# Expert rows, two norms and the second block's projections: one inversion for both roots, the final norm's vector on GpSimd, and three projection groups begun token tile by token tile

### What does this kernel compute?

```python
x = x + moe(...)                       # two gated expert rows per token
x = rms_norm(x, final_norm_g)          # end of first_block
# second_block
h = rms_norm_2(x, g_mix[l]) * (1.0 + scale1) + shift1
proj = h @ w_in[l]
q_a, lat, k_r, iq, ik, iw, q_b, k_b, v_b, f_b = jnp.split(proj, split_at, axis=-1)
```

### What was edited?

Both roots of a tile now come from two sums at once. With `g` the final norm's vector, the squares of `h` and of `h*g` are summed side by side; the second mean is formed from the two, and one reciprocal and one square root of two columns give both. `h*g` is made by DVE for tile 0 and by GpSimd for tiles 1 to 3, and GpSimd also writes the normed `h` back. PE turns tiles 0 and 1, then multiplies the three first projection groups (`iq` 0, `iq` 1, `ik`) for one token tile at a time, 128 columns wide, into banks 0 to 2, between the turns of the later tiles; the turns use banks 4 to 7 in alternation. `project_stage` then leaves out the products of those three groups.

```diff
-def project_stage(S, name, chunks, wring, lanes, n_banks):
+def project_stage(S, name, chunks, wring, lanes, n_banks, begun=()):
...
-                    for k in range(KD):
+                    for k in range(KD if i >= len(begun) else 0):
...
-                    last.then_inc(summed.sem, 1)
+                    if i >= len(begun):
+                        last.then_inc(summed.sem, 1)
...
-                    eng.wait_ge(summed.sem, summed.at(i + 1))
+                    if i >= len(begun):
+                        eng.wait_ge(summed.sem, summed.at(i + 1 - len(begun)))
...
+                def gain(t):
+                    pool.wait_ge(joined.sem, joined.at(2 * t + 2))
+                    nc.gpsimd.tensor_tensor(rows[t][:, 1, :], h[:, t, :], final_gain, ALU.mult).then_inc(gained_pool.sem, 1)
+
+                def restore(t):
+                    pool.wait_ge(roots.sem, roots.at(t + 1))
+                    wait_gained(pool, t)
+                    nc.gpsimd.tensor_tensor(h[:, t, :], rows[t][:, 1, :], r[:, t, 0:1].broadcast_to([P, D]), ALU.mult).then_inc(restored.sem, 1)
...
+                def invert(t):
+
+                    mean, scaled_mean = ss[:, t, 0:1], ss[:, t, 1:2]
+                    dve.wait_ge(squares.sem, squares.at(2 * t + 2))
+                    nc.vector.tensor_scalar(mean, mean, 1.0 / D, EPS, ALU.mult, ALU.add).then_inc(own.sem, 1)
+                    nc.vector.tensor_scalar(scaled_mean, scaled_mean, 1.0 / D, None, ALU.mult).then_inc(own.sem, 1)
+                    dve.wait_ge(own.sem, own.at(3 * t + 2))
+                    nc.vector.scalar_tensor_tensor(scaled_mean, mean, EPS, scaled_mean, ALU.mult, ALU.add).then_inc(own.sem, 1)
+                    dve.wait_ge(own.sem, own.at(3 * t + 3))
+                    nc.vector.reciprocal(ss[:, t, :], ss[:, t, :]).then_inc(inverse.sem, 1)
...
+                join(0, 0)
+                join(0, 1)
+                gain_first()
+                join(1, 0)
+                invert(0)
+                join(1, 1)
+                join(2, 0)
+                join(2, 1)
+                place(dve, 0, 1, shifted)
+                join(3, 0)
+                join(3, 1)
+                invert(1)
+                invert(2)
+                place(dve, 1, 1, shifted)
+                invert(3)
+                place(dve, 2, 1, shifted)
+                place(dve, 3, 1, shifted)
...
+                def normalise(t):
+                    act.wait_ge(inverse.sem, inverse.at(t + 1))
+                    nc.scalar.activation(r[:, t, :], ss[:, t, :], ACT.Sqrt).then_inc(roots.sem, 1)
+                    act.wait_ge(roots.sem, roots.at(t + 1))
+                    nc.scalar.activation(xn[:, t, :], rows[t][:, 1, :], ACT.Copy, scale=r[:, t, 1:2]).then_inc(normed.sem, 1)
...
+                def begin(t):
+                    for half in range(2):
+                        pe.wait_ge(placed[half].sem, placed[half].at(t + 1))
+                    for i, (c, m) in enumerate(begun):
+                        if t == 0:
+                            pieces_loaded = S.sig(f"p_loaded{c}")
+                            pe.wait_ge(pieces_loaded.sem, pieces_loaded.at(16 * len(pieces(chunks[c][0]))))
+                        for k in range(KD):
+                            nc.tensor.matmul(ps[i][:, t * P:(t + 1) * P], wring[c][:, k, m * P:(m + 1) * P],
+                                             xT[:, k, t * P:(t + 1) * P], start=(k == 0), stop=(k == KD - 1))
+
+                turn(0)
+                turn(1)
+                begin(0)
+                turn(2)
+                begin(1)
+                turn(3)
+                begin(2)
+                begin(3)
...
+                begun = [(0, 0), (0, 1), (1, 0)]
+                second_norm_stage(S, R, M, rows, final_gain, mix, ahead, chunks, ring, begun)
...
-                project_stage(S, "proj2", chunks, ring, [(2, [angles, rotation]), (2, [gate_log, latent]), (2, [scores]), (2, [search]), (2, [forget_sums])], 3)
+                project_stage(S, "proj2", chunks, ring, [(2, [angles, rotation]), (2, [gate_log, latent]), (2, [scores]), (2, [search]), (2, [forget_sums])], 3, begun)
```

More of the change, by code:

```diff
@@ L386, in _ @@
                 for c in range(NW, len(chunks)):
-                    sp.wait_ge(summed.sem, summed.at(ends[c - NW]))
+                    if ends[c - NW] > len(begun):
+                        sp.wait_ge(summed.sem, summed.at(ends[c - NW] - len(begun)))
                     load_chunk(S, sp, wring, c, chunks[c][0])
@@ L453, in project_stage @@
             loaded[b].base += loads_to(max([c for c in range(len(chunks)) if c % NW == b], default=-1))
-        summed.base += len(groups)
+        summed.base += len(groups) - len(begun)
         for who in count:
@@ L2083, in routing, with second_norm_stage @@
     return R
-def second_norm_stage(S, R, M, rows, final_gain, xn, ahead):
+def second_norm_stage(S, R, M, rows, final_gain, xn, ahead, chunks, wring, begun):
     nc, h, xT, ps = S.nc, S.h, S.xT, S.ps
@@ L2091, in second_norm_stage @@
     joined = S.sig("c_own")
-    got, squares, own, inverse, roots, ready = (S.sig("w_" + x) for x in ("got", "squares", "own", "inverse", "roots", "ready"))
-    n_squares, n_own, n_inverse, n_roots, normed, turned = (
-        S.sig("n_" + x) for x in ("squares", "own", "inverse", "roots", "normed", "turned"))
+    got, squares, own, inverse, roots, gained = (S.sig("w_" + x) for x in ("got", "squares", "own", "inverse", "roots", "ready"))
+    gained_pool, normed, turned, restored = (S.sig("n_" + x) for x in ("own", "normed", "turned", "inverse"))
+    placed = [S.sig("n_squares"), S.sig("n_roots")]
     with ExitStack() as st:
@@ L2097, in second_norm_stage, with turn_bank, wait_gained @@
         r = S.sb("second_r", [P, TT, 2], F32, st)
+        def turn_bank(t, half):
+            return ps[4 + 2 * (t % 2) + half]
+        def wait_gained(eng, t):
+            if t:
+                eng.wait_ge(gained_pool.sem, gained_pool.at(t))
+            else:
+                eng.wait_ge(gained.sem, gained.at(1))
         def place(eng, t, half, op):
@@ L2102, in place @@
                 k = 4 * half + kk
-                op(xT[:, k, t * P:(t + 1) * P], ps[2 * t + half][:, kk * P:(kk + 1) * P], M.gain1[:, k:k + 1], M.col[:, k:k + 1])
+                ins = op(xT[:, k, t * P:(t + 1) * P], turn_bank(t, half)[:, kk * P:(kk + 1) * P], M.gain1[:, k:k + 1], M.col[:, k:k + 1])
+            ins.then_inc(placed[half].sem, 1)
         with nc.Block("second_norm") as block:
@@ L2120, in _ @@
+                pool.wait_ge(got.sem, got.at(16))
+                for t in range(1, TT):
+                    gain(t)
+                for t in range(TT):
+                    restore(t)
             @block.vector
             def _(dve):
[L2122 to L2141, removed]
@@ L2143, in shifted, with join @@
-                def shifted(dst, src, gain, shift):
[L2144 to L2156, removed]
+                def join(t, c):
+                    if c == 0:
+                        dve.wait_ge(arrived[t].sem, arrived[t].at(32))
+                    else:
+                        dve.wait_ge(joined.sem, joined.at(2 * t + 1))
+                    nc.vector.scalar_tensor_tensor(h[:, t, :], rows[t][:, c, :], R.gates[:, t, c:c + 1], h[:, t, :], ALU.mult,
+                                                   ALU.add).then_inc(joined.sem, 1)
@@ new lines, in gain_first @@
+                def gain_first():
+                    dve.wait_ge(joined.sem, joined.at(2))
+                    dve.wait_ge(got.sem, got.at(16))
+                    nc.vector.tensor_tensor(rows[0][:, 1, :], h[:, 0, :], final_gain, ALU.mult).then_inc(gained.sem, 1)
+                def invert(t):
[7 more added lines that the diff above has]
+                    nc.vector.reciprocal(ss[:, t, :], ss[:, t, :]).then_inc(inverse.sem, 1)
@@ new lines, in shifted @@
+                def shifted(dst, src, gain, shift):
+                    return nc.vector.tensor_scalar(dst, src, gain, shift, ALU.mult, ALU.add)
+                join(0, 0)
[11 more added lines that the diff above has]
+                invert(2)
@@ L2158, in _, with square @@
+                place(dve, 1, 1, shifted)
+                invert(3)
+                place(dve, 2, 1, shifted)
+                place(dve, 3, 1, shifted)
             @block.scalar
             def _(act):
[L2160 to L2165, removed]
+                def square(t):
+                    act.wait_ge(joined.sem, joined.at(2 * t + 2))
+                    nc.scalar.activation(xn[:, t, :], h[:, t, :], ACT.Square, accum_out=ss[:, t, 0:1]).then_inc(squares.sem, 1)
@@ L2167, in normalise, with square_gained @@
+                def square_gained(t):
+                    wait_gained(act, t)
+                    nc.scalar.activation(rows[t][:, 0, :], rows[t][:, 1, :], ACT.Square, accum_out=ss[:, t, 1:2]).then_inc(squares.sem, 1)
                 def normalise(t):
-                    act.wait_ge(n_roots.sem, n_roots.at(t + 1))
```

(44 more changed lines are left out.)

### What did one profiled run look like?

How to read it: one execution, slowest core, us unless ns; L and a number is a source line. 1 busy time by engine, 2 the same in 40 slices (tenths; PEclk the granted TensorE clock), 3 DMA queues, 4 the chain that set the end, 5 groups by cost and what they waited for, 6 DMA issues and landing times. The chain is left out here.

```text
span 4359.8 us, 45503 instructions
## 1 busy us (share of the span) xinstructions
PE 3776.8 (87%) x17106; PEld 2506.1 (57%) x17106; DVE 1707.1 (39%) x3683; ACT 628.1 (14%) x1566; POOL 1097.7 (25%) x1162
## 2 busy tenths in 40 slices
PE   7989999998989999999999997998766767766676
PEld 3455777744747888888999993475322223222222
DVE  2052231013730000000000004748778776877655
ACT  1121000013520000000000003143211111111011
POOL 0010000001400000000000000004567777777775
PEclk9989999999989999999999998988888888888888
DMA  3143675230019888898777754026899999999998
GB/s 113 48 153 123 237 251 191 98 135 0 20 63 277 307 295 304 306 312 294 259 254 256 246 203 138 30 97 243 339 353 388 418 416 420 415 418 418 412 420 355
DMA packets 546999, 1092.57 MB, mean 251 GB/s; under 512 B 37497, under 2 KB 333830, under 8 KB 546742
## 3 DMA queue, kind: packets, MB, share of 16 engines
q1 hardware_dynamic: 393674, 539.66, 36.5%
q0 software_dynamic: 150768, 546.25, 31.2%
q10 hardware_dynamic: 2428, 5.03, 0.3%
HBM read 1069.55 MB, written 21.30 MB: 250 GB/s over the span
## 5 line engine op out<-in xcount | busy, mean ns | idle before, releaser
L3213 PE MATMUL banks<-peer_ring,consts 128*128 128x512 f32 x1512 | 843.7, 719 | 375.3 <-DMA peer_ring<-in_peer_v_dram,peer_expert 375.3
L3213 PEld LDWEIGHTS banks<-peer_ring,consts 128*128 128x128 f32 x1512 | 337.8, 231 | 876.2 <-DMA peer_ring<-in_peer_v_dram,peer_expert 468.0
L3412 DVE SCALAR_TENSOR_TENSOR peer_ring<-peer_ring,banks 128x1024 f32<-128x1024 f32 x512 | 594.1, 1218 | 254.0 <-DMA peer_ring<-in_peer_u_dram,peer_expert 253.0
L3117 POOL DMA_INDIRECT peer_ring<-in_peer_u_dram,peer_expert x512 | 484.9, 947 | 552.2 <-POOLq L2744 346.9
L3117 POOL DMA_INDIRECT peer_ring<-in_peer_v_dram,peer_expert x512 | 488.7, 955 | 182.7 <-issue 139.8
L2013 DVE TENSOR_TENSOR experts_hid<-experts_gs,banks 128x128 f32<-128x128 f32 (+1 forms) x224 | 66.7, 298 | 1175.9 <-ACT experts_gs L1983 1175.9
L1890 PEld LDWEIGHTS banks<-rows_xt,experts_wg 128*128 128x128 f32 x3584 | 446.9, 192 | 45.6 <-issue 45.4
L1890 PE MATMUL banks<-rows_xt,experts_wg 128*128 128x128 f32 (+1 forms) x3584 | 462.3, 282 | 11.8 <-DMA experts_wu<-in_moe_w_up_dram 9.7
L1890 PE MATMUL banks<-rows_xt,experts_wu 128*128 128x128 f32 (+1 forms) x3584 | 460.9, 282 | 0.0
L1890 PEld LDWEIGHTS banks<-rows_xt,experts_wu 128*128 128x128 f32 x3584 | 440.7, 192 | 0.0
L405 PE MATMUL banks<-xT,proj_w 128*128 128x512 f32 (+1 forms) x720 | 319.9, 602 | 8.1 <-PEq L3563 4.6
(11 more groups left out here) (502 smaller groups left out, 3766.7 us busy)
## 6 DMA issues: line engine op xcount, KB each, us to landing
experts_wg<-in_moe_w_gate_dram SPq DMA_DIRECT2D x112, 1024.0 KB, 5.1
experts_wu<-in_moe_w_up_dram SPq DMA_DIRECT2D x112, 1024.0 KB, 7.6
experts_wd<-in_moe_w_down_dram SPq DMA_DIRECT2D x112, 1024.0 KB, 8.0
ada_w<-in_w_ada_dram SPq DMA_DIRECT2D x12, 2048.0 KB, 8.0
ffn_wg<-in_ffn_w_gate_dram SPq DMA_DIRECT2D x22, 1024.0 KB, 7.8
ffn_wu<-in_ffn_w_up_dram SPq DMA_DIRECT2D x22, 1024.0 KB, 10.4
ffn_wd<-in_ffn_w_down_dram SPq DMA_DIRECT2D x22, 1024.0 KB, 11.8
y_rows<-blank SPq DMA_DIRECT2D x1, 12288.0 KB, 42.6
```

Of the source, the lines that this page charges most:

```text
L3117: pool.indirect_dma_start(out=ring[:, slot_of(kind, n, b), :], out_offset=None, in_=tables[kind == "value"], in_offset=bass.IndirectOffset ...
L3213: last = nc.tensor.matmul(ps[bank + hf][:, :], diag[:, n % 2 * B + b, :], ring[:, slot_of("value", n, b), hf * 512:(hf + 1) * 512], start= ...
L3412: nc.vector.scalar_tensor_tensor(row, row, 1.0, rows_at, ALU.mult, ALU.mult, accum_out=acts[:, t % 2, at:at + 1]).then_inc(dotted[q].sem, 1)
```

### What were the times without the change?

| what | us |
|---|---|
| time, median of 3 runs | 4361.31 |
| the profiled execution: span | 4359.8 |
| last expert row joined to the first product of the projection | 2641.0 to 2654.7 |
| PE busy in 2618 to 2656 | 9.17 of 38.00 |
| PE busy in 2656 to 2700 | 44.00 of 44.00 |
| PE busy in 2700 to 2760 | 60.00 of 60.00 |
| DVE busy in 2656 to 2700 | 17.23 of 44.00 |

### What did the forecast say?

Bound by the chain of joins, squares and roots up to the last placing, then TensorE alone from 2654.7 us. TensorE resuming 6.7 us later, despite groups ending 4.4 us earlier, plus some 2 us of clock: 8.7 us slower, 4370 us, range 4361 to 4377.

### Faster or slower?

The edit hardly moved the run time (+0.16%).

The changed kernel takes 4368.09 us (median of 20 runs, 4364.42 to 4373.53), the kernel before 4361.40 us (20 runs, 4355.18 to 4366.35): 6.7 us more, ratio 1.0016 with a 95% interval of 1.0010 to 1.0023, which is 4.4 to 10.0 us. The profiled executions span 4367.8 and 4359.8 us.

A forecast was written before the change was run, and what follows sets the result against it.

The forecast's parts named there:

- The end of the three projection groups: Last begun product in the norm's block, forecast near 2673 us against 2677.4 us before: 4.4 us gained.
- the first begun product: In the norm's block: both tiles turned and the first begun tile started at about 2644 us, last join ending near 2640.
- GpSimd's products lie beside the begun groups and cost nothing: In the norm's block: GpSimd's products were said to run beside TensorE's begun groups, at no cost in time.
- the size of the begun groups with the turns between them: 192 instructions of 128 columns at about 0.128 us, 24.6 us; 1.7 us for low clock, 2.6 us for turns.
- The idle time: TensorE's wait behind the begun groups, through angles (9.8 us) and group 0's copy: resuming at 2684 us, not 2677.3 us.
- The low clock behind it: In the projection, behind TensorE's wait: the clock, fallen in the idle time, costs some 2 us more.
- Nothing takes this up: After the rotation's product resumes 6.7 us late, TensorE is fully busy, so the delay is not won back.
- The strongest way to the other side: The angles or TensorE's later waits have unseen slack, leaving only the 4.4 us gained, 4357 us; faster by over 0.2% 0.10.
- The new norm was taken as the faster one: In the norm, the change was said to shorten the chain of joins, squares and roots up to the last placing.

### Why was the prediction right, and which of its steps missed?

Predicted was 4370 us, a sum of 8.7 us slower; measured were 6.7 us slower (4.4 to 10.0), 0.16%. The case that the prediction held most likely, slower by over 0.2% (chance 0.48), is not what the median shows; it lies in the one next to it, within 0.2% (0.42), and the interval of 0.10 to 0.23% reaches into both.

The main cause of the measured outcome is the one that the prediction named: VectorE's 9.8 us of work on the rotary angles stand at the start of the projection's block, ahead of the copy that frees the first bank. Before, they lay under 22.7 us of products; with those products moved into the norm's block nothing is left for TensorE meanwhile, and it stood idle for 10.97 us. With VectorE's part of the angles moved beside the begun products, and nothing else changed, the kernel took 4356.3 us, 11.8 us less than the changed kernel and 4.8 us less than the kernel before (1.7 to 9.6).

The steps one by one; times "behind the first join" count from VectorE's first join of expert rows in each trace.

- The end of the three projection groups was put 4.4 us earlier than before; it came 3.9 us earlier. That it is so near is luck, as two misses cancel. The first is the start: the first begun product was put about 18.0 us behind the first join (2644 us) and came at 22.1 us. The step that failed is "GpSimd's products lie beside the begun groups and cost nothing": they lie beside VectorE's joins, ahead of the begun groups, and two pairs of joins took 4.57 and 3.63 us instead of 2.6 while a one-column step took 2.27 us instead of 0.16. With these products cut to 8 of 1024 columns (a work left out) the first begun product started 16.9 us behind the first join and the kernel took 4361.45 us, 6.6 us less than the changed one. So a term put at nothing was worth about as much time as the whole measured loss, next to the wait for the angles. (The cut also takes away the waits for GpSimd's results, and the trace of that kernel is still 3.8 us behind the one of before where `kr`, the output named below, is copied out.)
- The other miss is the size of the begun groups with the turns between them: 24.6 + 1.7 + 2.6 = 28.9 us were forecast, and they took 25.4 us (2645.03 to 2670.43). At the full clock the products by tile took (5.52 + 10.88) / 144 = 0.114 us each. The forecast took the 0.128 us of products 144 columns wide for products 128 columns wide; scaled by the width it would have been 0.113 us, and 2.7 us less for the 192. This made good most of what the late start had cost.
- The idle time, forecast as 0.5 + 9.8 + 0.7 = 11.0 us, was 10.97 us.
- The low clock behind it was put at 2 us. The first two rotation products took 2.04 us instead of 1.02 and the first 16 products of 144 columns 3.92 us instead of 2.12. Together that is 2.8 us: 1.0 + 1.8.
- "Nothing takes this up" held in the projection: from 2700 to 2760 us TensorE was busy for all of 60 us in both kernels. The sum of the stage, -3.9 + 11.0 + 2.8 = 9.9 us, is what the traces show where ScalarE copies `kr` out, the first point from which both kernels do the same again: 10.0 us later behind the first join. From there to the end the two traces took 1665.1 us before and 1666.1 us after, so in them nothing was won back. The medians still differ by 6.7 us only. The interval holds 9.9, and the trace of after had reached its first join 3.1 us earlier than that of before, in code that the change does not touch; that single executions differ so much fits the gap, but which of 6.7 and 10 us is the change's true price stays open.
- The strongest way to the other side, 4357 us by the gain alone, needed slack under the angles. There was none for TensorE; about that time is reached when the angles are moved.
- The new norm was taken as the faster one. With no group begun early it was the slower: the block ended 33.9 us behind the first join instead of 28.7, and the kernel took 4368.1 us. With the old norm and only the begun groups it took 4369.3 us. Each part loses by itself, and together they lose no more than the second alone. GpSimd's products stand in the new norm's way here too: the second tile's normalise starts 19.1 us behind the first join with them, 14.0 us with them cut, and 16.3 us in the kernel before.

### What carries over to other kernels?

When work is moved ahead of the point where engines meet, ask what was hidden under it: here 22.7 us of products were the cover of 9.8 us of VectorE's angles, and the cover left while the angles stayed. Move the hidden work with its cover, which here turned 6.7 us of loss into 4.8 us of gain (1.7 to 9.6). Before elementwise work goes to GpSimd, look at what VectorE does in the same microseconds: here VectorE's instructions with two inputs in SBUF waited for it to end, and so did one with a single input of 512 columns.

### What did the runs show of the hardware?

GpSimd and VectorE did not share the time, they took turns. The kernel after, in the timeline, in the second inversion and the third:

```profile
2639.24 2.34 POOL L2135 TENSOR_TENSOR va<-h,ka 128x1024 f32<-128x1024 f32 x1 [2.48 <-DVE h L2155]
2639.32 2.27 DVE L2170 SCALAR_TENSOR_TENSOR second_ss<-second_ss 128x1 f32<-128x1 f32 x1
...
2643.39 1.89 POOL L2140 TENSOR_TENSOR h<-kb,second_r 128x1024 f32<-128x1024 f32 x1
...
2644.28 0.15 DVE L2167 TENSOR_SCALAR second_ss<-second_ss 128x1 f32<-128x1 f32 x1 [2.49 <-ACT vb L2203]
2644.36 0.14 DVE L2168 TENSOR_SCALAR second_ss<-second_ss 128x1 f32<-128x1 f32 x1
...
2644.53 0.76 DVE L2170 SCALAR_TENSOR_TENSOR second_ss<-second_ss 128x1 f32<-128x1 f32 x1
```

The one-column step ends at 2641.59, GpSimd's product at 2641.58; the next one ends at 2645.29, GpSimd's at 2645.28. It has two inputs in SBUF; the two steps ahead of it, with one input each, ran at 0.15 and 0.14 us beside the same product. The blocking goes both ways: GpSimd's first product, issued beside a running join, took 3.25 us where the next two took 2.35 and 2.34 us. The Trainium skill, "SBUF — State Buffer", section "Who interferes with whom", states this as a lock: a VectorE instruction with two SBUF inputs and a GpSimd instruction that reads SBUF contend, the one that comes first keeps the ports for its whole length, and an instruction with one input outside the two-port modes is free of it. The trace agrees in all three, down to an instruction of one column.

GpSimd's multiplication of 1024 columns by a broadcast column took 1.89 us, that by a full second row 2.34 us.

One input alone did not keep VectorE clear. With its angles moved beside GpSimd's last product, a multiplication of 512 columns by one column, SBUF to SBUF, took 2.00 us instead of 0.48 and ended 0.3 us behind that product (2657.87 and 2657.59). Placing a tile, four one-input steps out of PSUM banks, kept its 1.35 us beside a product of GpSimd in the kernel after (from 2634.25, the product from 2634.41). Which difference counts, the length, the operation or where the input lies, was not separated here.
